# Two-block layer on one core: smaller score squares, a later sine, and gate and projection pieces reordered around attention

### What does this kernel compute?

```python
# block 1: gated delta rule (o_a) and indexed attention (o_b)
bq, bk, iq, ik = rope(...), rope(...), rope(...), rope(...)     # sine and cosine of the positions
gate_a, gate_b = sigmoid(gate_a_in + b_gate[:D]), sigmoid(gate_b_in + b_gate[D:])
merged = gate_a * (o_a @ w_proj_a) + gate_b * (o_b @ w_proj_b)
x = x + merged @ w_out
...
# block 2: hgrn2_mixer, chunks of 64 tokens, and forgetting attention
diff = bt[:, :, :, None, :] - bt[:, :, None, :, :]
decay = exp(where(causal, diff, -inf))
scores = einsum('bhtc,bhsc,bhtsc->bhts', qt, kt, decay)
intra = einsum('bhts,bhsv->bhtv', scores, vt)
...
pr = softmax(q k^T * scale + forget terms); o = pr @ v
merged = gate_a * (y_a @ w_branch_a) + gate_b * (y_b @ w_branch_b)
```

### What was edited?

Four edits. The sine of the position angles moves on ScalarE behind the six copies of the turned q, k, v. The last gate chunk of block 1 is computed as two tiles in two PSUM banks, each with its own sigmoid, and the projection that reuses those banks takes its output halves in the other order. Quarters of the second projection chunk and halves of block 2's last gate chunk are placed around the turns of the probabilities. The recurrence scores are computed as 64 by 64 squares: at the diagonal level and the levels 1 to 32 the two squares on the diagonal of each 128 by 128 tile, at the level of 64 rows the one square of first-half keys and second-half queries; the remaining squares are not computed.

```diff
@@ ScalarE
             ahead(TOK[0][0])
-            act.wait_ge(s_trig, 1)
-            act.activation(cs[:, :, :, :], cs[:, :, :, :], ACT.Sin).then_inc(s_sin, 1)
             ahead(TOK[0][1])
             tok_in(0)
             ahead(TOK[1][0])
@@
                 act.activation(qkv[:, t, 512 * g:512 * g + 512], bank(j % 4), ACT.Copy).then_inc(s_qkv, 1)
+            act.wait_ge(s_trig, 1)
+            act.activation(cs[:, :, :, :], cs[:, :, :, :], ACT.Sin).then_inc(s_sin, 1)
             ahead(TOK[1][1])
@@
+            def last_gate_sigmoid():
+                act.wait_ge(s_last_gate, 1)
+                act.activation(gate[:, 14, :], bank(7)[:, 0:S], ACT.Sigmoid, bias=gate_bias(14)).then_inc(s_last_gate, 1)
+                act.wait_ge(w_used, GATE[7] + 1)
+                act.activation(gate[:, 15, :], bank(6)[:, 0:S], ACT.Sigmoid, bias=gate_bias(15)).then_inc(s_gate_ev, 1)
@@
-            gate_sigmoid(7)
+            last_gate_sigmoid()
@@
             gate_out(GATE2, 6, gate2, s_gate_ev2)
+            prob_tiles(prob2_t, 6)
             gate_out(GATE2, 7, gate2, s_gate_ev2)
-            prob_tiles(prob2_t, 6)
@@ TensorE
-            def project(PR, n, c, j, qs=range(4)):
+            def project(PR, n, c, j, qs=range(4), done=None):
...
-                              last=qs[-1] == 3)
+                              last=qs[-1] == 3 if done is None else done)
@@
             gate_chunk(GATE, 6, s_gate_ev)
-            gate_chunk(GATE, 7, s_gate_ev)
+            pe.wait_ge(s_gate_ev, 6)
+            hi, lo = chunk(GATE[7])
+            for c in range(2):
+                if c == 1:
+                    pe.wait_ge(s_gate_ev, 7)
+                for k in range(KD):
+                    o, cols = bank(7 - c)[:, 0:S], slice(P * c, P * c + P)
+                    pe.matmul(o, hi[:, k, cols], h_hi[:, k, :], start=(k == 0), stop=False)
+                    pe.matmul(o, hi[:, k, cols], h_lo[:, k, :], start=False, stop=False)
+                    m = pe.matmul(o, lo[:, k, cols], h_hi[:, k, :], start=False, stop=(k == KD - 1))
+                m.then_inc((s_last_gate, w_used)[c], 1)
+            pe.wait_ge(s_last_gate, 2)
+            project(PROJ, 0, 0, 0, (2, 3), False)
             pe.wait_ge(s_gate_ev, 8)
-            project(PROJ, 0, 0, 0)
+            project(PROJ, 0, 0, 0, (0, 1), True)
@@
             turn_probs(prob, 0, range(2, 6))
+            project(PROJ, 0, 1, 0, (2,))
             prob_times_v(prob_t, ...)
-            project(PROJ, 0, 1, 0, range(2, 4))
+            project(PROJ, 0, 1, 0, (3,))
@@
+                blocks = ((0, 0), (1, 1)) if n < len(LEVELS) else ((0, 1),)
                 for u in range(8):
                     b = bank(2 * (n % 2) + u // 4)[:, P * (u % 4):P * (u % 4) + P]
                     left, right = (hk[:, u, :], hq[:, u, :]) if n == 0 else (hx[:, n % 2, u, :],) * 2
-                    m = pe.matmul(b, left, right, start=True, stop=True)
+                    for keys, queries in blocks:
+                        r, c = slice(64 * keys, 64 * keys + 64), slice(64 * queries, 64 * queries + 64)
+                        m = pe.matmul(b[r, c], left[:, r], right[:, c], start=True, stop=True)
                 m.then_inc(s_hsc_ps, 1)
@@
             gate_chunk(GATE2, 6, s_gate_ev2)
-            gate_chunk(GATE2, 7, s_gate_ev2)
+            gate_chunk(GATE2, 7, s_gate_ev2, range(4))
             turn_probs(prob2, 2)
+            gate_chunk(GATE2, 7, s_gate_ev2, range(4, 8))
             prob_times_v(prob2_t, ...)
```

More of the change, by code:

```diff
@@ L391, in two_block_program @@
         s_ga = sem('first_branch_gated')
+        s_last_gate = sem("first_tile_of_last_gate")
         s_cols_ps, s_cols = sem("small_columns_in_psum"), sem("small_columns_in_sbuf")
```

### What did one profiled run look like?

One profiled execution on the slowest core, in us unless ns is written; L12 is line 12 of the kernel. 1 busy time (PEld: TensorE's weight loads), 2 busy tenths in 40 slices (PEclk: granted clock), 3 DMA queues, 4 the chain that ended last, 5 costly groups with the idle time before them and its releaser, 6 DMA issues.

```text
span 900.6 us, 16480 instructions
## 1 busy us (share of the span) xinstructions
PE 873.4 (97%) x7186; PEld 809.4 (90%) x7186; DVE 622.4 (69%) x761; ACT 484.6 (54%) x580; POOL 43.2 (5%) x66
## 2 busy tenths in 40 slices
PE   8999999998998999999999999999999999999997
PEld 8988899998977999999979888998989999999986
DVE  6879477698847964568887887886565655555564
ACT  5647713657525754367766643767545443343463
POOL 6000060000000000000000000121000000000000
PEclk9999999999998999999999999999999999999999
DMA  8846310424107985569975444253355656556421
GB/s 248 292 148 212 94 51 3 141 95 141 47 1 252 363 302 206 186 237 360 359 229 192 165 141 140 95 194 128 101 188 176 209 190 199 173 186 199 176 94 47
DMA packets 88904, 156.73 MB, mean 174 GB/s; under 512 B 7432, under 2 KB 61184, under 8 KB 84864
## 3 DMA queue, kind: packets, MB, share of 16 engines
q1 hardware_dynamic: 88144, 154.90, 50.9%
q10 hardware_dynamic: 688, 0.79, 0.3%
HBM read 154.62 MB, written 1.05 MB: 173 GB/s over the span
## 4 chain that ended last, share of the span: by engine, by line
PE 77%; DVE 14%; ACT 4%; SPq 2%; issue 2%; DMA 1%; POOL 0%; DVEq 0%; POOLq 0%; ACTq 0%
PE ps L1056 9%; PE ps L1059 8%; PE ps L1058 8%; PE ps L1111 7%; PE ps L1112 7%; PE ps L1113 7%; DVE w_lo L1838 5%; PE ps L1542 4%; PE ps L1543 4%; PE ps L1544 4%; PE ps L1310 3%; PE ps L1614 2%; PE ps L1616 2%; PE ps L1615 2%; ACT w_hi L566 2%
## 5 line engine op out<-in xcount | busy, mean ns | idle before, releaser
L1838 DVE TENSOR_TENSOR w_lo<-raw,w_hi 128x2048 fp32r<-128x2048 f32 (+2 forms) x148 | 334.1, 2263 | 136.7 <-ACT w_hi L566 135.4
L566 ACT ACTIVATE w_hi<-raw 128x2048 fp32r<-128x2048 f32 (+2 forms) x148 | 277.8, 1881 | 81.4 <-PE ps L1113 27.4
L1056 PE MATMUL ps<-h_hi,w_hi 128*128 128x256 f32 x736 | 210.5, 286 | 2.2 <-DVE h_lo L1848 1.4
L1058 PE MATMUL ps<-h_lo,w_hi 128*128 128x256 f32 x736 | 208.2, 283 | 0.0
L1059 PE MATMUL ps<-h_hi,w_lo 128*128 128x256 f32 x736 | 208.2, 283 | 0.0
L1056 PEld LDWEIGHTS ps<-h_hi,w_hi 128*128 128x128 f32 x736 | 141.1, 192 | 4.8 <-issue 3.2
L1058 PEld LDWEIGHTS ps<-h_lo,w_hi 128*128 128x128 f32 x736 | 141.1, 192 | 0.4
L1059 PEld LDWEIGHTS ps<-h_hi,w_lo 128*128 128x128 f32 x736 | 141.1, 192 | 0.0
L1111 PE MATMUL ps<-w_hi,h_hi 128*128 128x512 f32 (+1 forms) x240 | 93.9, 391 | 0.5 <-DVE h_lo L2247 0.5
L1112 PE MATMUL ps<-w_lo,h_hi 128*128 128x512 f32 (+1 forms) x240 | 92.7, 386 | 0.0
L1113 PE MATMUL ps<-w_hi,h_lo 128*128 128x512 f32 (+1 forms) x240 | 92.6, 386 | 0.0
(11 more groups left out here) (456 smaller groups left out, 1352.1 us busy)
## 6 DMA issues: line engine op xcount, KB each, us to landing
raw<-in_w_in SPq DMA_DIRECT2D x35, 1024.0 KB, 5.3
raw<-in_w_exp_up SPq DMA_DIRECT2D x16, 1024.0 KB, 6.0
raw<-in_w_exp_down SPq DMA_DIRECT2D x16, 1024.0 KB, 5.7
raw<-in_w_exp_gate SPq DMA_DIRECT2D x15, 1024.0 KB, 5.8
raw<-in_w_ffn_gate SPq DMA_DIRECT2D x11, 1024.0 KB, 5.4
raw<-in_w_ffn_up SPq DMA_DIRECT2D x11, 1024.0 KB, 5.4
raw<-in_w_ffn_down SPq DMA_DIRECT2D x11, 1024.0 KB, 4.9
raw<-in_w_out SPq DMA_DIRECT2D x8, 1024.0 KB, 5.1
```

What stands on the lines that cost most here:

```text
L566: act.activation(w_hi[:, j % SPL, 0:kt * n], raw[:, j % RAW, 0:kt * n], ACT.Copy).then_inc(w_high, 1)
L1056: pe.matmul(o, hi[:, k, cols], a_hi[:, k, :], start=(k == 0 and (whole or c == 0)), stop=False)
L1058: pe.matmul(o, hi[:, k, cols], a_lo[:, k, :], start=False, stop=False)
L1838: dve.tensor_tensor(w_lo[:, j % SPL, 0:kt * n], raw[:, j % RAW, 0:kt * n], w_hi[:, j % SPL, 0:kt * n].bitcast(F32), sub).then_inc(w_ready, 1)
```

### How long did it take before?

| | us |
|---|---|
| median time of 3 runs | 903.81 |
| the profiled execution's own time | 902.36 |
| its span | 900.6 |
| TensorE busy | 873.4 (97%) |
| VectorE busy | 622.4 (69%) |
| ScalarE busy | 484.6 (54%) |
| chain that ended last: TensorE, VectorE, ScalarE | 77%, 14%, 4% |
| mean granted clock of TensorE | 0.994 |

### Did it help?

The edit saved 0.95% of the run time.

The changed kernel takes 895.38 us (median of 4 runs, 894.88 to 895.78); the kernel before takes 903.97 us (median of 4, 903.46 to 904.65). The ratio is 0.9905, 95% interval 0.989 to 0.9921: faster by 8.6 us. The profiled execution took 895.78 us, its span is 894.0 us.

What follows compares the result with a forecast made beforehand. The prediction took TensorE to bound the kernel wherever the change acts. Scores 7.0, sine 1.4, turns 1.6 and gate banks 0 sum to 10.0 us, less 1 us for waits opening elsewhere: 894.8 us, range 892.5 to 899.5.

Steps and rivals of the forecast that it cites:

- TensorE bounds the kernel here: Wherever the change acts: TensorE is busy 97% of the span, without a gap in the recurrence, so time off it should reach the end.
- The scores, 7.0 us: Recurrence scores: squares at 0.030 us a pass save 0.8 us at each of seven levels (5.7), the last level 1.3.
- milder bad case: Recurrence scores: squares cost 0.055 us a pass, leaving only the last level and the waits as gains, about 899.5 us.
- VectorE just covers the shorter period: Recurrence: VectorE's slack of about 1.3 us a level just covers the shorter period of the score levels.
- The sine, 1.4 us: Turns of q, k, v: the copies no longer stand behind a wait for the angles; the 1.6 us wait goes, giving 1.4.
- The turns of the probabilities, 1.6 us: Two waits for the probability copies, 1.9 us, go; 0.3 comes back in block 1 with less projection to hide output conversion.
- The gate banks, nothing: The 0.9 us wait goes, but the next projection waits longer for VectorE's low part after its softmax: 0.
- The allowance of 1 us for waits that open elsewhere: Whole kernel: 1 us taken off the summed gain of 10.0 us, moving the forecast from 893.8 to 894.8 us.

### Why was the prediction nearly right in the total, and wrong in one term?

The total of 894.8 us was forecast and 895.38 measured, in the range of 892.5 to 899.5. The measured 8.6 us have two causes of about the same size: the recurrence's score products cost TensorE less, and TensorE's waits for ScalarE at the turns of q, k, v (1.6 us), at the probabilities (1.9) and at the gate (0.9) are gone, of which the last came back as a longer wait for VectorE. With only the 64 by 64 score squares the kernel took 899.77 us, 3.9 less than before; with everything but the squares it took 900.23, 3.4 less. The two add up to 7.3 us. The starts of the same products in the traces before and after, compared place by place, add up to 8.2. Both lie inside the interval of the whole (7.1 to 9.9 us). Part of the difference is the clock: its mean over an execution was 0.992 in some and 0.993 or 0.994 in others. Among those with 0.992 the medians are 904.18 us before, 900.06 with the squares alone, 900.24 with everything but the squares and 895.58 with the whole change: gains of 4.1, 3.9 and 8.6 us.

**TensorE bounds the kernel here, so time off it reaches the end: right.** The score levels start 6.75 us apart instead of 7.24, which with the last level makes 4.1 us over the eight, and nothing behind them gave it back: TensorE was 5.40 us earlier than before the change after the last level and 6.6 at the end.

**The scores, 7.0 us: the step that failed; they gave about 4 us.** The forecast price of a pass with 64-wide weights and 64 columns, 0.030 us, was measured exactly. Two things around it were missed.

- It said that seven levels would save 0.8 us each. They save 0.5. From the last weight product before a level to the second one behind it, 1.74 us pass; two ordinary steps are 0.45 and 32 passes 0.96, so 0.33 us is left over. Before the change the same sum leaves nothing (2.24 = 0.45 + 16 x 0.112). The load of the first half-width weights stands still for 0.35 us at each of the eight levels. With full-width weights and products of 64 columns that stop was gone, so it belongs to the change from full-width to half-width weights. The Trainium skill, TensorEngine Tiling (Array Packing), section Key Properties, says that changing the tiling mode, and not only the tile, drains TensorE; the stop of 0.35 us before each level agrees with that. The forecast put this at nothing, though the trace of the kernel before showed 0.33 us, twice, where products with 64-row weights are followed by full ones.
- It said that the last level would save 1.3 us because it has half the passes. It saved no more than the others. All its squares write one half of the columns, and passes on one half don't overlap: 16 of them took 1.15 us, as 32 that alternate do. Written to both halves in turn they took 0.69 us.

The forecast read its price from two rows, 0.060 us a pass with 64-wide weights and 128 columns and 0.029 with 64 by 64 weights and 64 columns, and took the difference for the number of columns. That was right. But in both rows the products go to both halves of the array's columns, which it did not say, and the last level's do not. On one half alone the kernel before takes 0.058 us a pass with 64 columns (16 passes in 1.09 us) and 0.109 from start to start with 128 (16 in 1.96 us), which is about twice the price of each row. The order then decides whether the two halves overlap. With sixteen passes on one half before sixteen on the other a level took 1.90 us instead of 1.15, and the kernel 901.11 us; in the product of probabilities and values, which changes halves after six passes, they overlap (0.060 us a pass, where one half alone takes 0.109). The forecast had set 0.055 us a pass as its milder bad case, and that is nearly what the squares pay in the other order. (Its sum for that case, 899.5 us, still counted the last level at the quick price, 1.3 us instead of 0.9.) It gave no reason why their order would be the quick one, so that it met the quick price is in part luck.

Full-width weights with 64 columns went at 0.110 us a pass, as with 128 columns (0.112), and that kernel took 914.77. So on one half, or on the whole width, the price follows the wider of weights and moving columns: 0.11 us where either has 128, 0.058 where both have 64. The Trainium skill, TensorE: Matmul & The Clock Gate, section LDWEIGHTS, gives a weight load in ns as its columns divided by 1.2, so 107 for 128 and 53 for 64; the passes with 64 moving columns took 110 and 58 ns, which agrees within 5 ns.

**VectorE just covers the shorter period: right, with little to spare.** In the changed kernel VectorE's copies of the scores first follow each other at 6.43 us without a wait for TensorE (starts at 513.04, 519.47, 525.90); TensorE's period is 6.75. The forecast 0.8 us a level would have made it 6.44, just at that limit.

**The sine, 1.4 us: right, a little small.** Moved alone it gave 2.1 us (901.83 against 903.98), with a wide interval (0.5 to 2.6 us), and 2.0 in the trace. The 1.6 us wait at the turns went, and with it what a stop costs besides its idle time: from the last product ahead of the turns to the first behind them 2.92 us passed before the change and 1.00 after. The first recurrence behind it started 2.0 us earlier with the same wait of 1.0 us.

**The turns of the probabilities, 1.6 us: right, a little small; 2.1 us by the places compared in the traces.** By the medians, everything but the squares gave 3.4 us and the sine alone 2.1, which leaves 1.3 for the turns and the gate banks; the intervals are too wide to tell 1.3 from 2.1. Both waits for ScalarE's copies, 0.84 and 1.01 us, are gone. The 0.3 us that less projection behind the products was to cost did not appear: no wait stands there.

**The gate banks, nothing: right, through another wait than the one named.** The wait for the sigmoid, 0.9 us, went, and TensorE arrived early at the first turns of the probabilities. There the wait for VectorE's softmax grew from 0.28 to 1.44 us, and the turns started 2.08 us earlier than before the change, no more than the products of 50 us before them (2.05). The wait of 1.05 us for the projection's low part behind it, which the forecast named, stayed as it was. This edit was not run alone, so that it gave nothing rests on the traces.

**The allowance of 1 us for waits that open elsewhere: not seen.** None opened but the one of the gate banks. What the traces lose in the middle is mostly the clock: 1.3 us in the second router product (3.26 us at a granted 0.5 against 1.96 at 1.0).

The total came out because errors cancel. The forecast gain was 9.0 us, the places compared in the traces add up to 8.2: the scores gave 2.9 less than forecast, the sine 0.6 and the turns 0.5 more, and the allowance of 1.0 wasn't needed.

### What carries over to other kernels?

Price a pass of a small float32 product by the wider of its weights and its moving columns: here both had to come down to 64 before a pass cost half. Then let products that write different halves of the columns follow each other closely, which halved the price again, and ask of every row that you take a price from whether it does so. Count a fixed 0.33 us, as measured here, for each block of half-width products between full-width ones. A wait that is taken from an engine is only worth the distance to its next wait: look first whether that one is a chain of another engine, which keeps its own time.

### What did the runs show of the hardware that was not expected?

- A float32 pass took 0.112 us with 128-wide weights and 128 moving columns, and 0.110 with 64. With 64-wide weights on one half of the array's columns it took 0.109 with 128 moving columns and 0.058 with 64, and 0.030 with 64 on alternating halves.
- Passes of both halves overlapped when the halves changed after two passes (0.030 us a pass) or after six (0.060 with 128 moving columns, against 0.109 on one half), and hardly when they changed after sixteen (a level took 1.90 us instead of 1.15).
- Before each block of half-width weights behind full-width ones the weight load stood still for 0.35 us, in all four kernels with squares; with full-width weights it did not.
- The granted clock falls to 0.5 in the router, after TensorE's short products with gaps, and comes back with the dense work at about 277 us. Where it falls differs between executions of the same stretch of program: in the second router product (3.26 us) or after it (1.96 us), which delays what follows by some 1.1 to 1.3 us. The profiled run of the changed kernel had the early fall, and so had those with the squares in another order, with full-width weights and with the last level on both halves; the kernel before, the scores alone, the sine alone and everything but the scores had the late one. The change alone does not decide it: the late ones have a mean granted clock of 0.994 and the early ones 0.992 (0.989 with the last level on both halves, which had a second fall). Of four executions of the changed kernel two had 0.994 and two 0.992, of ten of the kernel before five had 0.993 or 0.994 (902.97 to 903.64 us) and five 0.992 (903.61 to 904.72). Whether it makes the early fall likelier, so few runs don't show. A comparison of two single traces must take that out first.
